# VectorE takes its share of the dense part one quarter after the other engines, in a decoder layer with PEER experts

### Which function is being tuned?

```python
x1 = x + gt1[:, None, :] * (merged @ lp['w_out'])
h2 = modulate(rmsnorm(x1, lp['g_norm2']), sh2, sc2)
...
q = (hf @ w_pq).reshape(n, PEER_HEADS, 2, PEER_DHALF)
s = jnp.einsum('nhsd,hskd->nhsk', q, sub_keys)
...                                     # top 16 of both halves, top 16 of their sums
u = jnp.take(u_tab, ec, axis=0)
act = jax.nn.gelu(jnp.einsum('cd,ced->ce', hc, u), approximate=False)
wgt = (gc * act).astype(hc.dtype)
vr = jnp.take(v_tab, ec, axis=0)
return jnp.einsum('ce,ced->cd', wgt, vr)
```

### What was edited?

VectorE passes the limit of the quarter before to its dense course; at quarter 0 it does no dense work, and the last dense piece is done one quarter later. The loops of the other engines stay as they are, and so does the order of the dense work on each engine.

```diff
@@ in the loop of VectorE over the quarters, behind the dot products and the ranking
-                if k < len(LIMITS):
-                    course.until(LIMITS[k])
+                if 1 <= k <= len(LIMITS):
+                    course.until(LIMITS[k - 1])
```

### What did one profiled run look like?

The page is one execution under the profiler, slowest core; times in us unless marked ns, Lnnn a source line. Parts: engine busy times, 40 slices in busy tenths (PEclk is TensorE's granted clock), DMA queues, the critical chain, the costliest instruction groups (busy, mean ns, idle before and its releaser), DMA issues.

```text
span 2142.2 us, 22583 instructions
## 1 busy us (share of the span) xinstructions
PE 1395.5 (65%) x7058; PEld 892.6 (42%) x7058; DVE 1238.9 (58%) x3120; ACT 511.8 (24%) x1464; POOL 1134.8 (53%) x1046
## 2 busy tenths in 40 slices
PE   6989999876978587898867774343433343443345
PEld 5877888665645355665644541111111110111011
DVE  3355111386988788656767566556555556555521
ACT  2436100232354343111223321112111112111111
POOL 0000000155655466657656667777777767777773
PEclk9999999988979789889988895555565565655557
DMA  9744334599999789989999999999999999999995
GB/s 352 269 142 181 128 142 167 174 366 397 375 355 367 298 329 372 409 304 409 405 409 369 410 394 391 358 348 380 360 349 372 356 362 364 372 368 356 351 353 201
DMA packets 203590, 704.92 MB, mean 329 GB/s; under 512 B 22696, under 2 KB 32240, under 8 KB 203184
## 3 DMA queue, kind: packets, MB, share of 16 engines
q0 software_dynamic: 149760, 545.33, 66.7%
q1 hardware_dynamic: 53712, 158.16, 20.2%
HBM read 692.84 MB, written 12.64 MB: 329 GB/s over the span
## 4 chain that ended last, share of the span: by engine, by line
issue 18%; POOL 18%; DMA 9%; PE 6%; DVE 4%; another core or an unknown queue 1%; ACT 1%; POOLq 0%; SPq 0%; ACTq 0%; DVEq 0%
POOL arena L1890 18%; DMA arena<-in_v_tab,pku 6%; PE y L1028 4%; PE acc L739 2%; DMA arena<-key_rows 2%; DVE arena L1739 2%; DMA arena<-in_u_tab,pku 1%; PE acc L859 1%; POOLq L1886 0%; DMA key_rows<-arena 0%; DVE pku L1760 0%; DVE pku L1772 0%; DVE pk L1759 0%; ACT pk L1301 0%
## 5 line engine op out<-in xcount | busy, mean ns | idle before, releaser
L1890 POOL DMA_INDIRECT arena<-in_u_tab,pku x520 | 569.5, 1095 | 609.2 <-DVE pku L1796 339.5
L1739 DVE CUSTOM_DVE_ANT_0 arena<-arena 128x1024 f32<-128x1024 f32 x520 | 625.8, 1223 | 405.6 <-DMA arena<-in_u_tab,pku 364.0
L1890 POOL DMA_INDIRECT arena<-in_v_tab,pku x520 | 562.3, 1081 | 295.7 <-issue 148.1
L1028 PE MATMUL y<-arena 128*32 128x512 f32 x2080 | 416.2, 918 | 438.5 <-DMA arena<-in_v_tab,pku 426.7
L739 PE MATMUL acc<-arena 128*128 128x256 f32 (+1 forms) x2816 | 663.7, 396 | 32.4 <-DVE arena L1421 13.0
L739 PEld LDWEIGHTS acc<-arena 128*128 128x128 f32 x2816 | 549.0, 197 | 159.1 <-issue 63.1
L1028 PEld LDWEIGHTS y<-arena 128*32 128x32 f32 x2080 | 81.8, 144 | 671.4 <-issue 670.5
L1013 PE MATMUL turned<-arena 128*128 128x256 f32 x128 | 63.2, 589 | 162.0 <-DVE arena L1812 117.5
L1013 PEld LDWEIGHTS turned<-arena 128*128 128x128 f32 x128 | 27.8, 262 | 231.2 <-DVE arena L1812 155.8
L1301 ACT ACTIVATE pk<-pk 128x1 f32<-128x1 f32 x520 | 103.5, 281 | 2.1
L1298 ACT ACT_TABLE_LOAD x35 | 44.9, 1283 | 180.0 <-issue 155.1
(11 more groups left out here) (209 smaller groups left out, 1342.0 us busy)
## 6 DMA issues: line engine op xcount, KB each, us to landing
arena<-w_mod SPq DMA_DIRECT2D x48, 512.0 KB, 5.5
arena<-w_pq SPq DMA_DIRECT2D x32, 512.0 KB, 3.6
arena<-w_xr SPq DMA_DIRECT2D x20, 512.0 KB, 9.0
arena<-w_qk SPq DMA_DIRECT2D x20, 512.0 KB, 6.4
arena<-w_gr SPq DMA_DIRECT2D x20, 512.0 KB, 3.6
arena<-w_rnn SPq DMA_DIRECT2D x16, 640.0 KB, 3.8
arena<-in_u_tab,pku POOLq DMA_INDIRECT x520
arena<-in_v_tab,pku POOLq DMA_INDIRECT x520
```

The costliest lines, as they stand in the source:

```text
L1028: mm = pe.matmul(y[rows, h, :], spread[g % NTURN][:, 32 * j:32 * j + 32], vt_row[j][:, h * 512:(h + 1) * 512], start=first and (g < GROUPS ...
L1739: dve.tensor_tensor_reduce(u_row[j], u_row[j], hcur[tile % 2], 1.0, 0.0, ALU.mult, ALU.add, dots[g % 2][:, j:j + 1]).then_inc(s_urd, 1)
L1890: pool.indirect_dma_start(out=row, out_offset=None, in_=table, in_offset=bass.IndirectOffsetOnAxis(ap=idx, axis=0), **more).then_inc(signa ...
```

### How long did it take before?

| what | before |
|---|---|
| median of 3 runs | 2146.88 us (2137.11 to 2148.75) |
| profiled execution: time, span | 2144.0 us, 2142.2 us |
| TensorE busy | 1395.5 us (65%) |
| VectorE busy | 1238.9 us (58%) |
| GpSimd busy | 1134.8 us (53%) |
| ScalarE busy | 511.8 us (24%) |
| packets in the queue of the gathers | 66.7% of 16 DMA engines' span |
| packets in the queue of the plain loads | 20.2% of 16 DMA engines' span |
| mean rate of HBM traffic | 329 GB/s |

### Did it help?

Slower: a run takes 1.5% more time than it did.

The changed kernel takes 2175.75 us (median of 10 runs, 2172.36 to 2189.83) against 2146.19 us for the kernel before (10 runs, 2137.11 to 2161.6). The ratio is 1.0147 with a 95% interval of 1.0118 to 1.0175: slower, by about 30 us. The ratios in this text are the recorded ones, with their interval, and differ by up to 0.003 from the quotient of the medians beside them (1.0138 here). The profiled execution of the changed kernel took 2191.83 us with a span of 2190.0 us, against 2144.0 and 2142.2 us; it is a long one for its kernel, so its trace shows 48 us where the medians differ by 30 us.

A forecast was written before the change was run, and what follows sets the result against it. No engine alone was taken to set the mixed part's pace: DMA engines nearly full, gathers waiting for VectorE or TensorE. A price of 21 us less a gain of 12 us gave +9 on 2147, so 2156 us, range 2118 to 2205 us.

The forecast's parts named there:

- the direction is slower: In the mixed part, about 380 to 1300 us, later VectorE hand-overs outweigh the gain: net +9 us; chance 0.48 of slower by over 0.5%.
- The gain: Mixed part: a third of VectorE's 36.6 us of waits inside its dense share returns through earlier dot products and gathers, about 12 us.
- The price: Mixed part: sixteen hand-overs to TensorE and ScalarE lengthen by 4 us each, 64 us, of which a third, 21 us, reaches the end.
- roughly the dot products and the ranking of one quarter, an estimate of 4 us: The amount by which each of eight attention steps and about eight changes of stage was forecast to get longer.
- five PSUM tiles of slack: Products have this reserve between TensorE and VectorE, so plain blocks of dense work were forecast not to feel VectorE's lateness.
- The way to a faster kernel: Mixed part: u buffers freed a quarter earlier, DMA share 1.00, all 36.6 us and part of GpSimd's 93.9 us won; about 2105 us.

### Why the kernel got slower, and where the prediction was right and wrong

The main cause of the 1.5% is that VectorE's part of the second chunk's attention, the masking and normalising, came late. With every dense share delayed but those of this attention, the kernel ran at 1.0017 of the time before (0.9999 to 1.0035), against 1.0147 with them delayed too: 1.3 of the 1.5% (an estimate of 28 us, from 1.3% of 2147). The count of gathers agrees: 41 of the 48 us by which the two traces differ are lost in the 24 quarters around that attention. In attention TensorE, VectorE and ScalarE hand one small tile back and forth (scores, mask, exponentials, normalising, transposes). While TensorE waits for a normalised tile it does not come to the v sums behind it in its order (in one step of the trace 17.2 us), GpSimd gets no free v buffer (20.4 us), and since one in-order loop issues the gathers of both tables, the u gathers stop as well, and for 15 us the DMA engines move 7 GB/s in place of 410. Around 800 to 900 us the DMA share fell from 0.98 to 0.73 and the rate from 380 to 277 GB/s. Lost gather time does not come back: the part with experts alone already runs at a DMA share of 0.97.

Two things lie in front of the delayed share, and each is about half. With only the next two dot products in front (the ranking moved behind the share) the kernel took 1.0066 of before. The ranking in front costs the other 0.8%, and most of that is its wait for key rows, the 128 KB that it reads: with the key rows loaded a quarter or more earlier in both kernels, the change cost 0.8% in place of 1.5%. The load of the key rows is issued by SyncE behind a weight load that waits for TensorE's product, so the ranking cannot start before TensorE's product plus the time to the first use of the load, 8.5 us in the trace (851.29 to 859.78 us). In the kernel before the mask and the normalising did not stand behind that.

- That the direction is slower, since hand-overs get longer and TensorE then frees v buffers late, was right, and the traces show that path for the ranking in front. The likeliest time, 2156 us, lay below the measured 2175.75 us, which is inside the wide range of 2118 to 2205 us.
- The gain, 12 us from VectorE's waits inside its dense share, is seen in no run. The waits did shrink (15.7 to 2.1 us and 12.0 to 5.5 us), and with all but the attention delayed they shrank as well (to 1.0 and 5.6 us), yet that kernel was not faster than before; whether a small gain there is hidden by an equal cost was not separated. In the changed kernel VectorE reaches its waits for u rows (65.0 to 75.3 us) and key rows (46.9 to 76.7 us) sooner, and these grew by more.
- The price, sixteen hand-overs (eight attention steps, eight changes of stage) of 4 us each of which a third reaches the end (21 us), is the term that was mis-sized, and it was sized as one mean over unlike things. Everything outside attention together, changes of stage and gain, came to +0.17%. The attention steps cost 1.3%, about 28 us. The step that failed is "roughly the dot products and the ranking of one quarter, an estimate of 4 us": the first part of a ranking comes every eighth quarter and brings a wait for a load, 5.7 and 11.6 us in the two attention steps behind one, and TensorE was held 12.4 and 17.2 us there (2.7 and 3.0 us before). Two such shares delayed alone cost 0.55% (0.31 to 0.8%), about 12 us, and putting those two alone back in time left 0.64% of the 1.47%. Both errors point the same way: without the gain the sum gives 2168 us, and the rest up to the measured time is the price.
- That five PSUM tiles of slack spare the plain blocks fits the same 1.0017; the tiles themselves were not varied.
- The way to a faster kernel (u buffers freed earlier, DMA share 1.00 all through the mixed part, 2105 us) asked for VectorE's waits to be what holds gathers back. Once VectorE is late for the others, GpSimd waits for TensorE instead (70.8 to 108.8 us).

What stays open: whether the 0.17% outside attention is real, since its interval reaches 0.9999. The split between dot products and ranking rests on two comparisons that agree (0.66% with the ranking behind the share, 0.8% with early key rows in both kernels), but each ratio is uncertain by about 0.3%, and the changed kernel itself was not measured again beside the later runs, in which the kernel before took 2155 to 2157 us in place of 2146 us. How being late by two dot products costs 0.66% was not followed step by step.

### What carries over to other kernels?

When in-order engines are woven together, price a delay of one engine's share by what will then stand in front of it, waits for transfers included, and not by the mean length of a step; above all where a ring of engines passes tiles one by one with hardly any in reserve. Count independent work units in both traces to find the quarters where time is lost, and count on an engine whose own order the change leaves alone: here 41 of 48 us lay in 24 of 260. And look at what a small load is queued behind: a load whose data are ready gains by being issued ahead of loads that must wait (moving it ahead and moving it a quarter earlier were one edit here, so the two are not told apart).

### What did the runs show of the hardware and the kernel that was not expected?

The load of 128 KB of key rows, issued 0.42 us behind a weight load of 640 KB, took 8.5 us from issue (851.29 us) to first use (859.78 us) while the DMA engines were at a share of 0.98 (851 to 860 us), and 9.4 us in the kernel before (824.55 to 833.94 us, share 0.94). The Trainium skill ("DMA: Bandwidth & Descriptors", section "Anatomy of one DMA — SWDGE (gpsimd) path") fits one DMA of the GpSimd path as 2.0 us plus its bytes at 436 GB/s, which would be an estimate of 2.3 us for this size; this load is one of SyncE and shares the engines with gathers and the weight load, and the measurement decides for a load in such company.

Issuing it one quarter or more earlier, with nothing else changed, took the kernel before from 2157.32 to 2134.83 us, ratio 0.9877 (0.9843 to 0.9911), four runs: more than the longest of VectorE's waits inside its dense share, 15.7 us, on which the forecast gain was built.
